# Packing the small constants and the gate's up-projection of a hybrid attention block into two transfers

**Profiler page.** The page is one execution under the profiler, slowest core; times in us unless marked ns, Lnnn a source line. Parts: engine busy times, 40 slices in busy tenths (PEclk is TensorE's granted clock), DMA queues, the critical chain, the costliest instruction groups (busy, mean ns, idle before and its releaser), DMA issues.

```text
span 275.1 us, 4959 instructions; the slowest of 8 cores (269.4 to 275.1 us)
## 1 busy us (share of the span) xinstructions
PE 227.7 (83%) x1424; PEld 201.1 (73%) x1424; DVE 170.8 (62%) x290; ACT 148.5 (54%) x297; POOL 79.3 (29%) x140
## 2 busy tenths in 40 slices
PE   4695967898989999800399999989999999999990
PEld 4684966797978899800398899867998676788890
DVE  0642557869696989600478785454999766576423
ACT  3644754677483858100556445166694987467221
POOL 3012256949476535200152000030000124231101
PEclk9899799999999999975579999999999999999996
DMA  5989687474747445664500424755364250558011
GB/s 89 286 207 239 217 251 263 107 274 102 210 156 226 152 113 88 118 96 71 204 4 5 150 39 139 177 179 157 89 163 135 76 152 4 150 119 262 6 76 76
DMA packets 15823, 38.71 MB, mean 141 GB/s; under 512 B 3203, under 2 KB 7094, under 8 KB 15670
## 3 DMA queue, kind: packets, MB, share of 16 engines
q1 hardware_dynamic: 15798, 38.41, 51.0%
HBM read 35.78 MB, written 2.62 MB: 140 GB/s over the span
## 4 chain that ended last, share of the span: by engine, by line
PE 52%; DMA 20%; POOL 8%; SPq 6%; issue 5%; DVE 4%; ACT 3%; POOLq 0%; DVEq 0%; ACTq 0%
PE acc L1541 26%; DMA w_raw<-w_groups 11%; PE m_bank L1519 8%; DMA xt_raw<-xt 8%; POOL line L614 3%; PE m_bank L1585 2%; PE m_bank L1568 2%; SPq L455 2%; PE m_bank L1655 1%; PE sfx L1674 1%; PE m_bank L1635 1%; PE m_bank L1634 1%; POOL tot L600 1%; PE sfx L1703 1%; PE acc L1703 1%
## 5 line engine op out<-in xcount | busy, mean ns | idle before, releaser
L1541 PE MATMUL acc<-w_slot,xt_own 128*128 128x512 f32 x240 | 59.1, 397 | 1.2 <-ACT vb L939 1.2
L1541 PEld LDWEIGHTS acc<-w_slot,xt_own 128*128 128x128 f32 x240 | 44.0, 189 | 11.4 <-issue 2.5
L1519 PE MATMUL m_bank<-kw_s,x_s 128*128 128x256 f32 x336 | 46.1, 294 | 3.3 <-DVE kw_s L1113 3.2
L1519 PEld LDWEIGHTS m_bank<-kw_s,x_s 128*128 128x128 f32 x336 | 43.6, 201 | 4.8 <-issue 4.7
L414 ACT ACTIVATE w_slot<-w_raw,gain_col 128x512 fp32r<-128x512 f32 x40 | 26.4, 719 | 37.6 <-DMA w_raw<-w_groups 37.6
L424 DVE SCALAR_TENSOR_TENSOR w_slot<-w_raw,gain_col,w_slot 128x512 fp32r<-128x512 f32 x40 | 28.0, 745 | 30.1 <-ACT w_slot L414 30.0
L1465 PE MATMUL acc<-wkr,xt_s 128*128 128x272 f32 x240 | 33.2, 291 | 3.6 <-DVE xt_s L1022 2.8
L1465 PEld LDWEIGHTS acc<-wkr,xt_s 128*128 128x128 f32 x240 | 31.0, 188 | 4.8 <-issue 4.7
L573 POOL TENSOR_SCALAR ms<-ss 128x1 f32<-128x1 f32 x16 | 3.9, 243 | 74.4 <-ACT junk L711 74.1
L1484 PE MATMUL g_bank<-up_s,r_t 128*128 128x256 f32 x14 | 3.4, 327 | 21.3 <-DVE r_t L1153 21.3
L1022 DVE TENSOR_TENSOR xt_s<-xt_raw,xt_s 128x1024 fp32r<-128x1024 f32 x13 | 16.6, 1281 | 5.9 <-ACT xt_s L698 5.6
(11 more groups left out here) (204 smaller groups left out, 404.5 us busy)
## 6 DMA issues: line engine op xcount, KB each, us to landing
w_raw<-w_groups SPq DMA_DIRECT2D x28, 512.0 KB, 4.7
x_raw<-x SPq DMA_DIRECT2D x16, 512.0 KB, 7.1
xt_raw<-xt SPq DMA_DIRECT2D x14, 512.0 KB, 7.8
bias_lines<-line SPq DMA_DIRECT2D x1, 1536.0 KB
xt_raw<-xt SPq DMA_DIRECT2D x4, 256.0 KB, 6.6
bias<-bias_lines SPq DMA_DIRECT2D x8, 128.0 KB, 3.2
y<-x SPq DMA_DIRECT2D x1, 1024.0 KB, 8.6
out<-probs_t SPq DMA_DIRECT2D x2, 320.0 KB, 2.2
```

The source lines that it names most:

```text
L1519: last = nc.tensor.matmul(m_bank[kt // 2][:, kt % 2 * GKW:kt % 2 * GKW + GKW], x_s[:, s, a, kt * P:(kt + 1) * P], kw_s[:, w, s, :], start= ...
L1541: last = nc.tensor.matmul(acc[b][:, :], src, w_home(g)[:, w, kt, :], start=(kt == 0 and n == 0), stop=(kt == KT - 1 and n == 2))
```

**Starting point.**

- median of 3 runs: 277.66 us (276.55 to 277.78)
- profiled execution, span of the slowest core (core 1): 275.1 us
- own time of the profiled execution: not recorded beside its span
- spans of the eight cores: 269.4 to 275.1 us
- busy: PE, DVE, ACT, POOL: 83%, 62%, 54%, 29%
- chain that ended last: PE 52%, DMA 20%, POOL 8%, SyncE's queue 6%
- of it, transposed tiles / weight pieces: 8% / 11%
- DMA packets: 15,823, of them 3,203 under 512 B
- DMA busy, first eight of 40 slices (6.9 us each): 5 9 8 9 6 8 7 4 tenths
- PE busy, first eight of 40 slices: 4 6 9 5 9 6 7 8 tenths

**Reference program.**

```python
def hybrid_layer(x, norm_gain, w_in, w_gate_up, b_gate, rel_bias, sinks, gla_norm_gain, w_out):
    h = rmsnorm(x, norm_gain)
    q_a, k_a, v_a, z_a, q_g, k_g, v_g, z_g, r_g = jnp.split(h @ w_in, idx, axis=-1)
    # 8 heads, 2 key heads, window 128, T5 bias of the distance, one sink logit per head
    attn = sliding_window_attention(q_a, k_a, v_a, sinks, rel_bias) * jax.nn.silu(z_a)
    gk = jax.nn.log_sigmoid(r_g @ w_gate_up + b_gate) / 16.0
    # 4 heads, 64 keys, 128 values: a decayed running state over all tokens before
    o = gla_chunked(q_g, k_g, v_g, gk)
    gla = rmsnorm(o, gla_norm_gain) * jax.nn.silu(z_g)
    return x + jnp.concatenate([attn, gla], axis=-1) @ w_out

def reference(x, ...):                       # x is (1, 2048, 1024), float32
    for l in range(1):
        x = hybrid_layer(x, ...)
    return rmsnorm(x, final_norm_gain)
```

**Change tried.** The norm gain, the gated head's gain, the mask term of the first core, the sinks and the bias table come in one array of 50 columns by 128 partitions, loaded first of all. The up-projection and its bias come in one array of 128 rows, three copies with zeros between them, loaded behind x tile 1; the memset that cleared the buffer goes.

```diff
+CC_GAIN, CC_GLA, CC_PEN, CC_SINK, CC_REL = 0, KT, KT + 1, KT + 2, KT + 2 + AH
+CC = CC_REL + NUM_BUCKETS
+UP_COPIES = 3
...
-        gain_col = sb("gain_col", [P, KT])
-        gla_gain_col = sb("gla_gain_col", [P, 1])
-        pen = sb("pen", [P, 1])
+        const = sb("const", [P, CC])
+        gain_col, gla_gain_col = const[:, CC_GAIN:CC_GAIN + KT], const[:, CC_GLA:CC_GLA + 1]
+        pen, sink = const[:, CC_PEN:CC_PEN + 1], const[:, CC_SINK:CC_SINK + AH]
+        rel_t = const[0:AH, CC_REL:CC_REL + NUM_BUCKETS]
...
-                sp.dma_start(gain_col[:], norm_gain.rearrange("l (k p) -> (l p) k", p=P),
-                             allow_slow_non_contiguous=True).then_inc(gain_loaded, 16)
+                sp.dma_start(const[:], consts).then_inc(const_loaded, 16)
                 load_w(G_KR, 0)
                 load_xt_halves(0)
                 load_w(G_KR, 2)
...
                 load_xt_halves(1)
                 load_xt(2)
                 load_x(0)
-                sp.wait_ge(up_cleared, 1)
-                for c in range(3):
-                    sp.dma_start(up_raw[32 * c:32 * c + GR, :], w_gate_up[0]).then_inc(up_loaded, 16)
-                    sp.dma_start(up_raw[32 * c + GR:32 * c + GR + 1, :], b_gate).then_inc(up_loaded, 16)
                 load_xt(3)
                 load_x(1)
+                sp.dma_start(up_raw[:], up).then_inc(up_loaded, 16)
                 load_xt(4)
                 load_x(2)
                 load_xt(5)
                 load_x(3)
-                sp.dma_start(rel_t[:], rel_bias.rearrange("b h -> h b"),
-                             allow_slow_non_contiguous=True).then_inc(const_loaded, 16)
-                sp.dma_start(sink[:], sinks[0].partition_broadcast(P)).then_inc(const_loaded, 16)
-                sp.dma_start(gla_gain_col[:], gla_norm_gain.rearrange("l v -> v l"),
-                             allow_slow_non_contiguous=True).then_inc(const_loaded, 16)
-                sp.dma_start(pen[:], halo).then_inc(const_loaded, 16)
                 for q in range(PAIRS):
                     if 2 * q + 6 < STEPS:
                         load_xt(2 * q + 6)
...
-                nc.gpsimd.memset(up_raw[:], 0.0).then_inc(up_cleared, 1)
...
-                        pool.wait_ge(const_loaded, 64)
+                        pool.wait_ge(const_loaded, 16)
                         pool.wait_ge(line_set, 2)
...
-                act.wait_ge(gain_loaded, 16)
+                act.wait_ge(const_loaded, 16)
                 split_hi(act, G_KR, range(2))
...
-                act.wait_ge(up_loaded, 16 * N_UP)
+                act.wait_ge(up_loaded, 16)
                 nc.scalar.activation(up_s[:], up_raw[:], ACT.Copy).then_inc(up_hi, 1)
...
+    consts = np.zeros((P, CC), np.float32)
+    consts[:, CC_GAIN:CC_GAIN + KT] = on_partitions(norm_gain, KT)
+    consts[:, CC_GLA:CC_GLA + 1] = on_partitions(gla_norm_gain)
+    consts[:, CC_SINK:CC_SINK + AH] = np.asarray(sinks).reshape(1, AH)
+    consts[:AH, CC_REL:CC_REL + NUM_BUCKETS] = np.asarray(rel_bias).T
+    up = np.zeros((P, GKW), np.float32)
+    for c in range(UP_COPIES):
+        up[32 * c:32 * c + GR] = np.asarray(w_gate_up)[0]
+        up[32 * c + GR] = np.asarray(b_gate)[0]
...
+        own = consts.copy()
+        own[:, CC_PEN] = NEG if c == 0 else 0.0
```

More of the change, by code:

```diff
@@ L105, with hybrid_block @@
 SCALE_CUT = 5 * D // 8
-def hybrid_block(nc, xt, x, halo, w_kr, w_groups, norm_gain, w_gate_up, b_gate, rel_bias, sinks, gla_norm_gain,
-                 final_norm_gain, out):
+CC_GAIN, CC_GLA, CC_PEN, CC_SINK, CC_REL = 0, KT, KT + 1, KT + 2, KT + 2 + AH
+CC = CC_REL + NUM_BUCKETS
+UP_COPIES = 3
+def hybrid_block(nc, xt, x, consts, up, w_kr, w_groups, final_norm_gain, out):
     line_dram = nc.dram_tensor("bias_lines", (AH, P, 3 * P), F32)
@@ L135, in hybrid_block @@
         rq = sb("rq", [P, 2])
-        sink = sb("sink", [P, AH])
         nsink = sb("nsink", [P, AH])
@@ L197, in hybrid_block @@
             fsum = s1("fsum", [P, 2, 2])
-            rel_t = s1("rel_t", [AH, NUM_BUCKETS])
             line = s1("line", [AH, 3 * P])
@@ L251, in hybrid_block @@
         wkr_loaded = [sem(f"wkr_loaded{i}") for i in range(2)]
-        gain_loaded = sem("gain_loaded")
         const_loaded = sem("const_loaded")
         up_loaded = sem("up_loaded")
-        up_cleared = sem("up_cleared")
         const_set = sem("const_set")
@@ L373, in w_gain @@
                 return gain_col[:, kt:kt + 1]
-            return gla_gain_col[:, 0:1] if kt >= HALF else 1.0
+            return gla_gain_col if kt >= HALF else 1.0
         def w_piece(g, kt):
@@ L432, in hybrid_block @@
         LOADS = [W_EARLY[0:1], W_EARLY[1:2], [], W_EARLY[2:4]] + [W_EARLY[n:n + 1] for n in range(4, 8)]
-        N_UP = 6
         WARM_UP = 24
@@ L608, in _ @@
                     if q == 0:
-                        pool.wait_ge(const_loaded, 64)
+                        pool.wait_ge(const_loaded, 16)
                         pool.wait_ge(line_set, 2)
-                        nc.gpsimd.tensor_scalar(nsink[:], sink[:], -1.0, None, ALU.mult).then_inc(nsink_set, 1)
+                        nc.gpsimd.tensor_scalar(nsink[:], sink, -1.0, None, ALU.mult).then_inc(nsink_set, 1)
                     for a, b, k in runs[per_turn * q:per_turn * q + per_turn]:
@@ L659, in _ @@
                 pool.wait_ge(bias_loaded, 16 * AH)
-                nc.gpsimd.tensor_scalar(bias[:, :, 0:P], bias[:, :, 0:P], pen[:, 0:1], None, ALU.add)\
+                nc.gpsimd.tensor_scalar(bias[:, :, 0:P], bias[:, :, 0:P], pen, None, ALU.add)\
                     .then_inc(bias_ready, 1)
@@ L1253, in bias_max @@
                         dve.wait_ge(nmx_ready, 2 * t + 2)
-                        nc.vector.tensor_tensor(sinkd[:, t], sink[:], nmx[:, t], ALU.add).then_inc(sinkd_ready, 1)
+                        nc.vector.tensor_tensor(sinkd[:, t], sink, nmx[:, t], ALU.add).then_inc(sinkd_ready, 1)
                 def denominators(t):
@@ L1823, in build_program @@
     out = nc.dram_tensor("out", (2, P, D), F32, kind="ExternalOutput").ap()
[L1824 to L1827, removed]
+    hybrid_block(nc, given("xt", (PAIRS, P, 2, KT, P)), given("x", (PAIRS, P, 2, D)), given("consts", (P, CC)),
+                 given("up", (P, GKW)), given("w_kr", (P, KT, KR)), given("w_groups", (7, P, KT, NW)),
+                 given("final_norm_gain", (D,)), out)
     return nc
@@ L1849, with on_partitions @@
               cols(C_ZA, AW), cols(C_ZG, GW), w_mix[:, :NW], w_mix[:, NW:]]
+    def on_partitions(v, n=1):
+        return np.asarray(v).reshape(n, P).T
+    consts = np.zeros((P, CC), np.float32)
[7 more added lines that the diff above has]
+        up[32 * c + GR] = np.asarray(b_gate)[0]
     shared = {
@@ L1852 @@
         "w_groups": np.ascontiguousarray(np.stack([by_slices(w) for w in groups])),
-        "norm_gain": np.ascontiguousarray(norm_gain), "w_gate_up": np.ascontiguousarray(w_gate_up),
-        "b_gate": np.ascontiguousarray(b_gate), "rel_bias": np.ascontiguousarray(rel_bias),
-        "sinks": np.ascontiguousarray(sinks), "gla_norm_gain": np.ascontiguousarray(gla_norm_gain),
-        "final_norm_gain": np.ascontiguousarray(final_norm_gain),
+        "up": up, "final_norm_gain": np.ascontiguousarray(final_norm_gain),
     }
@@ L1864 @@
         tiles = tiles.reshape(PAIRS, 2, P, D)
+        own = consts.copy()
+        own[:, CC_PEN] = NEG if c == 0 else 0.0
         in_maps.append(shared | {
+            "consts": own,
             "x": np.ascontiguousarray(tiles.transpose(0, 2, 1, 3)),
             "xt": np.ascontiguousarray(tiles.reshape(PAIRS, 2, P, KT, P).transpose(0, 4, 1, 3, 2)),
-            "halo": np.full((P, 1), NEG if c == 0 else 0.0, np.float32),
         })
```

**After the run.** New time over old: 1.0073, so slower.

The changed kernel takes 279.51 us in the median of 20 runs (276.76 to 285.22), beside 278.02 us for the kernel before on the same chips (20 runs, 273.89 to 281.05). The ratio is 1.0073, with a 95% interval of 1.004 to 1.0105: about 2.0 us slower (1.5 us by the two medians). The forecast was 275.9 us, faster.

What follows compares the result with a forecast made beforehand. The first 45 us were taken as bound by the arrival of x and its transpose through one queue. Gains of 1.2 + 1.0 = 2.2 us, less about 0.4: 277.66 - 1.8 = 275.9 us, 8 in 10 between 273.3 and 278.4.

Steps and rivals of the forecast that it cites:

- tile 6's earlier issue: SyncE's queue, 21.24 to 25.27 us: without the four constant loads, tile 6's load gains at most 1.2 us.
- queue time for the small packets: In the transfer queue: about 1,660 element-sized packets give way to 128 for the constants; 1 us allowed, between nothing and 2.
- the moved copy: ScalarE's up-projection copy, at 19.14 us before transposed tile 3, may wait for x tile 1; about 0.4 us lost.
- the two gains: In the first 45 us: 1.2 us from tile 6's load and 1.0 us of queue time from fewer packets, 2.2 us together.
- The forecast's own way to the other side: ScalarE stalls at the copy until about 23.5 us; tile 6 asked for 2 us late; about 279.2 us; slower by over 0.5%: 0.13.
- Program order is what hands the wait on: On ScalarE, in order: a stall at the up-projection's copy would start its split of tile 3 2 us late.
- What is won or lost early is carried through the prefix: After 45 us, waits are relative to the tiles' pace, so the gain should carry through, with no fixed point swallowing it.

**Why the prediction was wrong.**

The forecast was 275.9 us (273.3 to 278.4), from 277.66 us; the changed kernel measured 279.51 us beside 278.02 us, 1.0073 of the kernel before (1.004 to 1.0105). The sum was: 1.2 us for tile 6's earlier issue, 1.0 us of queue time for the small packets, less 0.4 us for the moved copy. So 1.8 us faster was forecast and about 2.0 us slower measured. By the point estimates 1.2 of these 3.8 us are the copy's, which cost 1.6 us in place of 0.4, and 2.2 us are the two gains, of which nothing was seen; the rest is within the intervals.

**The main cause of the loss is the place of the up-projection.** Its transfer was moved behind x tile 1, and ScalarE copies it, in program order, ahead of transposed tile 3. In the changed kernel all eight cores wait there, 3.6 us in the mean (0.0 before), and TensorE starts tile 3 3.3 us later. With the old eleven transfers kept and only the six of the up-projection moved behind x tile 1, the kernel took 1.0059 of the time before (1.0022 to 1.0096): about 1.6 of the 2.0 us lost, by the point estimates. That the place costs is shown; how much of the 2.0 us it is, is not: with all packed and the up-projection put back ahead of tile 3 the kernel took 1.0047 (1.0009 to 1.0086), so only 0.7 us less than the changed one, and the intervals overlap.

- *The copy behind x tile 1 costs 0.4 us.* This step failed: the mechanism was named rightly and mis-sized, by order alone 1.6 us (0.6 to 2.7). The forecast's own way to the other side had it nearly in full: the copy at about 23.5 us in place of 19.14, tile 6 asked for 2 us late, about 279.2 us, so 1.5 us slower. Measured: copy at 23.5 us in the mean, tile 6 asked for 2.9 us late (26.2 us in place of 23.4), about 2.0 us slower. The moved transfer landed behind x tile 1 on every core, and when x tile 1 lands could be read in the kernel before: on core 1 ScalarE's squares of it wait for its data until 24.72 us, and in the mean of the cores they start at 22.0 us.

```profile
24.72 1.06 ACT L711 ACTIVATE junk<-x_raw 128x1024 bf16<-128x1024 f32 x1 [1.97 <-DMA x_raw<-x]
```

The Trainium skill, "DMA: Bandwidth & Descriptors", section "Queues, rings and completion order", says that each DMA engine consumes descriptors in ring order. The trace agrees: the 128 KB of the up-projection, issued behind x tile 1's 512 KB, landed 11.34 us after their issue on the slowest core, 0.3 to 0.8 us behind x tile 1 on all eight, and the copy started then.

- *Program order is what hands the wait on.* Shown by two runs with the changed kernel's transfers. With only the copy and the low part moved later, TensorE met the wait instead (it waits for the split up-projection ahead of tile 3), and the ratio was 1.0262 (1.0215 to 1.0309), or 1.019 by its profiled run of 281.84 us alone. With TensorE's wait also moved to the gate product that reads the value it was 1.0035 (0.9994 to 1.0075). No term of the sum had the clock in it, and the wait has a second price there: TensorE's first twelve products on tile 3 took 1.70 us in the mean before, 2.15 us in the changed kernel, 2.36 and 2.50 us in two executions with the order alone changed, 2.93 us with the copy moved later, and 1.75 us with both moved; the granted clock over them was 0.94 to 1.00 before and 0.50 to 0.67 with the copy moved later.
- *Tile 6 is issued 1.2 us earlier without the constants' four issues.* The issue was right, its worth was not, and this is the second step that failed: with the constants packed alone tile 6 was issued at 22.17 us in place of 23.37, but its split began at 33.24 us in place of 32.80, and the ratio was 1.0032 (0.9991 to 1.0072). Before, seven of eight cores waited there for tile 6's data; with the constants packed alone three do, for 0.72 us at most, and the others come late from the work ahead of it. That x tile 1, at 22.9 us in place of 22.0, made this work late is argued from the chain of one core, and 0.9 us is also what one kernel scatters between two executions. The row of the issue was read as if nothing else would become the last wait.
- *The small packets cost 1 us of queue time.* Not seen. The first transposed half reached ScalarE 0.4 us earlier (7.60 in place of 8.01 us), and later arrivals were no earlier. The Trainium skill, "DMA: Bandwidth & Descriptors", section "Rules for kernel authors", advises to coalesce many small transfers into a large one; here that alone, with no wait added, measured 1.0032 to 1.0047 over four kernels, so no gain.
- *What is won or lost early is carried through the prefix (the walk over the pairs).* In the direction right: in one execution of each, the changed kernel is 1.35 us late at TensorE's first product of keys and x, 1.6 us at the store of the bias lines (94.5 in place of 92.8 us) and 2.1 us at ScalarE's first weight split after it. But one kernel's executions differ by 1.1 us at the first and 1.7 us at the last of these points, so that nothing was recovered is not shown to a microsecond.

What stays open: four kernels with packed constants and no wait at the copy stand at 1.0032, 1.0035, 1.0039 and 1.0047. One of these intervals excludes 1. So the packing may cost 0.3 to 0.5% by itself, or nothing: an unused buffer of 96 bytes, with nothing packed and nothing moved in the queue, measured as much (1.0029, 0.9998 to 1.006). Whether the shift of the large buffers by these 96 bytes costs is open too: packed, with the old alignment restored, the ratio was 1.0039 (0.9998 to 1.0081). One difference goes with the packing: between 16 and 24 us the cores move 212 to 268 GB/s (mean of the eight) in the six kernels with packed constants, and 276 to 291 in the four executions without; x tile 1 reaches ScalarE at 22.9 to 23.7 us in place of 22.0 in the four kernels above, but also at 22.8 us with the unused buffer alone. Why was not found.

**What to carry to other kernels.**

When transfers are merged, look at where the merged one stands in the queue and at which engine first waits for it in program order; that wait ends with the transfers ahead of it, whatever its own size. A small transfer belongs ahead of large ones that are needed later, or its consumer and every wait for it belong just before the instruction that reads the value. An issue that comes earlier is worth what the next wait in line leaves of it, and here, where a transfer landed some ten microseconds after its issue, no gain was measured. Before a transfer is moved behind another, read in the old trace when that other one lands, and take it as the earliest time of the moved one.

**What the runs showed of the hardware.**

- Loads issued earlier didn't arrive earlier. In the kernel before, the cores' DMA engines were already busy for 0.96 and 0.95 of the time from 8 to 16 and from 16 to 24 us (278 and 276 GB/s, means of the eight). With the constants packed alone the cores moved 238 GB/s from 16 to 24 us and 335 GB/s from 24 to 32 us, where the kernel before moved 276 and 282; x tile 1 came 0.9 us later although it was issued 0.8 us earlier (13.3 in place of 14.1 us). With the changed kernel's transfers and both the copy and TensorE's wait late, transposed tile 3 was issued at 10.3 us in place of 13.7, and ScalarE waited for its data on all eight cores and began its split at 20.1 us, where it had begun at 19.8.
- TensorE came back slower from a long wait. Its first twelve products on tile 3 took 1.67 to 1.77 us on the eight cores of the kernel before, after 0.0 to 1.70 us of idle time, at a granted clock of 0.94 to 1.00. With the copy late they came after 2.26 to 6.65 us of idle time and took 2.39 to 3.06 us, at 0.50 to 0.67; the products are the same, and the clock is what differs. With the wait moved behind them they took 1.74 to 1.75 us at 1.00.
- GpSimd's fills of the bias lines differ from core to core: the first eight took 2.40 us on core 1 of the kernel before, where VectorE stood idle for nearly all of them, and 6.29 us on core 3 of the changed kernel, where VectorE worked through the same stretch. All 32 fills took 16.4 to 20.0 us on a core before and 18.6 to 20.0 us after, so they carry little of the difference; the cause was not tried.
